# LayerNorm loaded in two halves through GpSimd's queue, with its statistics as one contiguous broadcast load

## The chip, the cores and the metric

The kernel runs on all 8 cores of one Trainium2 chip as one launch. Each core has its own engines: TensorE (PE, matrix products; PEld is its weight load), VectorE (DVE), ScalarE (ACT), GpSimd (POOL) and SyncE (SP). SyncE does no arithmetic here: it issues DMAs. GpSimd issues DMAs too, and does a few element-wise steps. The cores don't talk to each other. The metric is the device time in microseconds of the slowest core.

## The reference, cut to what matters

Four layers of a streaming encoder. Each layer computes h = RMSNorm(x), z = h @ w_in, three head groups from the columns of z, and x + concat(groups) @ w_out. The change touches group A, a convolution with a LayerNorm over its 512 channels per frame:

```python
u = a_val * jax.nn.sigmoid(a_glu)
conv_in = jnp.concatenate([conv_left, u], axis=1)
c = causal_dwconv(conv_in, conv_w, conv_b)            # width 31, 512 channels
c = jax.nn.silu(layer_norm(c, conv_ln_g, conv_ln_b))  # mean and variance over the 512 channels
c = c @ w_pw + b_pw                                   # the pointwise projection
y_a = c * jax.nn.silu(a_gate)
```

Group B is a banded attention in blocks of 64 frames, and group C an attention into 256 memory tokens. Both run on the same engines beside group A.

## The kernel before

**Tiling.** Each core owns 1024 prompt frames of one of the two sequences, with up to 512 frames of history recomputed, and 16 sample frames. Channels lie on the 128 partitions, frames along the free axis. In layer l group A has `conv_len(l) - 4` columns of 8 frames each (182, 166, 150 and 134 for l = 0 to 3), the last two of which are the sample's 16 frames.

**Order.** `make_plan` gives every piece of work an event with a due time; the sorted list is the plan, and each engine walks it in order and skips what is not its own. So every engine and both DMA queues have a fixed order, written by these numbers, and an instruction that waits holds up all that stands behind it on its engine. Main events are the projections `("p", l, m, i)` (output chunk m of `w_in`, frame tile i, 16 matmuls each) and `("o", l, m, i)` (the output projection). Attention items (`S` scores, `T` DMA transpose on SyncE, `AV` product) are spread between them. Weights (`w`) come through GpSimd's queue into a ring of six buffers; the load for a unit waits until TensorE is done with the unit six before it.

**LayerNorm's path.** The convolution's result lies with 16 channels x 8 phases on the partitions. `Sa` stores it from `cst` to the DRAM tensor `cd` (SyncE) and `Sp` sums it and its square over the channels in PSUM. `LS`, `La` and `Lb` make mean and reciprocal deviation in `lst`, 8 partitions wide, and `Lb` stores them to the DRAM tensor `ld` (SyncE, five DMAs). Then four quarters k = 0 to 3 of the frames follow. For each, `LR` (SyncE) loads four channel blocks c of `cd` (128x8x44 elements in layer 0) and two statistics rows from `ld`, each read once for each of the 128 partitions. `L1` (VectorE, L1613 and L1615) multiplies and subtracts on all four channel blocks at once, `LT` (ScalarE L1305 and L1307, VectorE L1622) makes the swish of one channel block into `cbb`, and `PW` (TensorE L1132, VectorE L1633) is the pointwise projection and the product with the gate. All four quarters use the same buffers in `za`, so `LR` of quarter k waits for the last `LT` of quarter k-1. Quarter 3 is two columns wider, for the sample: those two columns lie behind four unused ones, and come in DMAs of their own (L899, L904, 128x8x2 elements). `PW` of quarter 3 stands before the last projections of the gates, and the loads of the residual x (`ol`, L919) stand behind `LR` of quarter 3 on SyncE.

The steps of `make_plan` that set this order are, in the kernel before:

```python
tn = tl + 7.0                     # tl: due time of LS
te = start[("o", l, 0, 0)] - 8.0
pitch = min((te - (tn + 22)) / 3, 24.0)
for k in range(4):
    t = tn + k * pitch
    at(t, "LR", l, k)
    at(t + 8.0, "L1", l, k)
```

## Time and profile before

| | before |
|---|---|
| median of 3 runs | 2842.14 us (2813.95 to 2845.69) |
| the profiled execution's own time | 2823.83 us |
| its span on the slowest core (core 5) | 2822.3 us |
| spans of the eight cores | 2709.6 to 2822.3 us |
| PE busy | 2325.7 us (82%) |
| DVE, ACT, POOL busy | 1290.3, 1021.7, 272.9 us |

All rows are of core 5. A row of the timeline gives the start and the length in microseconds, the engine, the line of the kernel, output<-input, the count, and in brackets the idle time before it with what ended it. A row of the waits gives who waited for whom: the sum in us, how often, and the longest. A row of a stage table gives the stretch, its length, then the busy time of PE, PEld, DVE, ACT and POOL with the number of instructions, TensorE's granted clock as a share of 2.4 GHz, the DMA engines' share and GB/s.

### The profile page before, as it was taken

To read this page: it belongs to the slowest core of one execution; us is meant where nothing else is said; L and a number is where in the kernel's file an instruction comes from. 1 tells how busy PE (TensorE), PEld (TensorE's weight loads), DVE (VectorE), ACT (ScalarE), POOL (GpSimd) and SP (SyncE) were. 2 spreads that over 40 slices of the span, in tenths; PEclk is the share of its full clock that TensorE was granted. 3 is DMA by queue.
4 is the path that set the end of the run, shared out by engine and by line. 5 is a ranking of instruction groups with operands and counts; after the bars stand their busy time and mean duration, and the time that the engine had idled before them with its cause. 6 is when DMAs were issued, how large, how long until landed. Compare 5 with 4: busy or idle time off the path is not lost.

```text
span 2822.3 us, 47372 instructions; the slowest of 8 cores (2709.6 to 2822.3 us)
## 1 busy us (share of the span) xinstructions
PE 2325.7 (82%) x15104; PEld 1341.1 (48%) x15104; DVE 1290.3 (46%) x2907; ACT 1021.7 (36%) x2966; POOL 272.9 (10%) x414
## 2 busy tenths in 40 slices
PE   4898987848999988868399999978499878877596
PEld 3454543414545555534155555544255555544364
DVE  5333764523353347645234435755234424755335
ACT  6443444312332444433134244443134233433133
POOL 1000110000002001100000200100000300100003
PEclk9999998979999999989699999999799999989798
DMA  8467565443765676655187677754377587654375
GB/s 232 89 95 106 107 112 83 68 69 69 202 179 102 102 120 110 103 78 77 25 196 191 131 118 125 122 93 75 54 178 196 113 97 122 119 95 69 70 153 162
DMA packets 415376, 325.06 MB, mean 115 GB/s; under 512 B 301472, under 2 KB 364320, under 8 KB 412576
## 3 DMA queue, kind: packets, MB, share of 16 engines
q0 software_dynamic: 40672, 136.38, 31.3%
q1 hardware_dynamic: 374464, 185.65, 29.1%
q8 instruction: 129, 2.11, 0.3%
q14 instruction: 111, 0.91, 0.1%
HBM read 355.67 MB, written 61.81 MB: 148 GB/s over the span
## 4 chain that ended last, share of the span: by engine, by line
PE 54%; DMA 15%; DVE 11%; ACT 8%; issue 7%; SPq 4%; DVEq 0%; POOL 0%; ACTq 0%; POOLq 0%
PE ps L981 27%; PE ps L1148 9%; PE ps L1153 9%; DMA za<-ld 6%; DMA hx<-hx 4%; DMA ud<-za 2%; ACT hx L1247 2%; SPq L897 2%; DVE hx L1550 2%; DVE negm L1529 2%; ACT th L1305 1%; DMA za<-ud 1%; PE ps L1107 1%; PE ps L1132 1%; PE ps L1041 1%
## 5 line engine op out<-in xcount | busy, mean ns | idle before, releaser
L981 PE MATMUL ps<-hx,ring 128*128 128x512 bf16 (+9 forms) x7328 | 1391.4, 348 | 97.2 <-DVE gt L1447 69.0
L981 PEld LDWEIGHTS ps<-hx,ring 128*128 128x128 bf16 x7328 | 718.5, 100 | 678.0 <-issue 158.0
L1247 ACT ACTIVATE hx<-ps,negm 128x192 bf16<-128x192 f32 x608 | 250.1, 417 | 471.1 <-DVE negm L1529 470.9
L1148 PE MATMUL ps<-gy,ring 128*128 128x448 bf16 (+4 forms) x1536 | 306.5, 334 | 0.0
L1153 PE MATMUL ps<-gy,ring 128*128 128x512 bf16 (+6 forms) x1536 | 300.3, 337 | 1.8 <-DVE gt L1447 1.8
L1529 DVE TENSOR_REDUCE negm<-ps 128x2 f32<-128x386 f32 (+1 forms) x308 | 168.9, 551 | 200.0 <-PE ps L1048 199.8
L1641 DVE TENSOR_TENSOR za<-ps,za 128x512 f32<-128x512 f32 (+6 forms) x192 | 112.3, 585 | 306.3 <-PE ps L1153 302.4
L1148 PEld LDWEIGHTS ps<-gy,ring 128*128 128x128 bf16 x1536 | 148.0, 97 | 116.3
L1153 PEld LDWEIGHTS ps<-gy,ring 128*128 128x128 bf16 x1536 | 143.6, 98 | 117.1 <-issue 5.6
L1320 ACT ACTIVATE hx<-za,par 128x448 bf16<-128x448 f32 (+4 forms) x144 | 94.2, 654 | 275.8 <-DVE za L1641 275.8
L1225 ACT ACTIVATE th<-ps 128x512 f32<-128x512 f32 (+6 forms) x192 | 97.7, 510 | 246.3 <-PE ps L981 244.8
L719 POOL DMA_DIRECT2D ring<-w_in_r x151 | 81.2, 539 | 1092.3 <-PE ps L981 877.7
L1132 PE MATMUL ps<-za,zb 128*128 128x352 bf16 (+7 forms) x256 | 54.0, 359 | 157.0 <-DVE za L1622 145.6
L1447 DVE SCALAR_TENSOR_TENSOR gt<-th,ps 128x320 bf16<-128x320 f32 (+6 forms) x144 | 83.5, 580 | 197.8 <-ACT th L1225 197.7
L1041 PE MATMUL ps<-biasP_s,identb 128*128 128x386 bf16 x304 | 101.6, 334 | 57.1 <-ACT hx L1247 54.4
L1550 DVE TENSOR_SCALAR hx<-hx,rec 128x192 bf16<-128x192 bf16 (+1 forms) x616 | 117.9, 265 | 9.5 <-DVE rec L1544 0.7
L1247 ACT ACTIVATION_READ_ACCUMULATOR hx<-ps,negm 128x1 f32 x608 | 120.2, 198 | 0.0
L1209 ACT ACTIVATE gy<-ps 128x448 bf16<-128x448 f32 (+4 forms) x96 | 48.7, 508 | 175.6 <-PE ps L981 175.5
L1132 PEld LDWEIGHTS ps<-za,zb 128*128 128x128 bf16 x256 | 26.8, 112 | 178.9 <-issue 166.1
L1650 DVE TENSOR_TENSOR za<-za 128x320 f32<-128x320 f32 (+6 forms) x180 | 108.2, 601 | 5.0 <-ACT za L1331 4.6
L1276 ACT ACTIVATE zb<-ps,mneg 128x256 bf16<-128x256 f32 (+1 forms) x168 | 78.0, 471 | 83.1 <-DVE mneg L1557 83.0
L1613 DVE TENSOR_TENSOR za<-za 128x1408 f32<-128x1408 f32 (+7 forms) x16 | 23.0, 1437 | 181.1 <-DMA za<-ld 181.1
(180 smaller groups left out, 2513.9 us busy)
## 6 DMA issues: line engine op xcount, KB each, us to landing
ring<-w_in_r POOLq DMA_DIRECT2D x152, 512.0 KB, 7.0
ring<-w_out_r POOLq DMA_DIRECT2D x64, 512.0 KB, 6.5
ring<-w_mkv_r POOLq DMA_DIRECT2D x32, 512.0 KB, 7.4
xscr<-za SPq DMA_DIRECT2D x48, 256.0 KB, 3.0
xscr<-za SPq DMA_DIRECT2D x48, 232.0 KB, 6.6
za<-xb SPq DMA_DIRECT2D x8, 1024.0 KB, 12.9
za<-xscr SPq DMA_DIRECT2D x32, 256.0 KB, 6.3
za<-xscr SPq DMA_DIRECT2D x32, 232.0 KB, 5.0
```

The lines of the kernel that those rows point to most:

```text
L981: mm = e.matmul(ps[:, 0:n], lhsT=wt[:, 128 * k:128 * k + 128], rhs=hT[:, k, t0:t0 + n], start=k == 0, stop=k == KC - 1)
L1041: e.matmul(ps[:, 0:386], lhsT=identb[:], rhs=biasP[:, j, :], start=True, stop=False)
L1132: mm = e.matmul(ps[:, 0:n2], lhsT=wpw[:, m, 128 * c:128 * c + 128], rhs=cbb_of(l, k)[:, c, :], start=c == 0, stop=c == 3)
L1148: e.matmul(ps[:, 0:nm], lhsT=w, rhs=y, start=False, stop=False)
L1153: mm = e.matmul(ps[:, 0:n], lhsT=w, rhs=y, start=k == 0, stop=k == KC - 1)
L1225: e.activation(out=t[:, 0:n], in_=ps[:, 0:n], func=AF.Tanh, scale=0.5).then_inc(th_set, 1)
L1247: x = e.activation(out=P[b][:, o:o + 192], in_=ps[:, 1 + 192 * kv:193 + 192 * kv], func=AF.Exp, bias=negm[b][:, q:q + 1], scale=1.0, accum ...
L1320: e.activation(out=hT[:, m, t0:t0 + n], in_=x[:, 0:n], func=AF.Copy, scale=par[(l + 1) % 2][:, m:m + 1])
L1529: e.tensor_reduce(out=m, in_=sc, axis=AX, op=ALU.max, negate=True).then_inc(s_max, 1)
L1550: x = e.tensor_scalar(out=p, in0=p, scalar1=rec[a % 2][:, q:q + 1], scalar2=None, op0=ALU.mult)
L1641: e.tensor_tensor(out=x[:, 0:n], in0=ps[:, 0:n], in1=x[:, 0:n], op=ALU.add).then_inc(ps_done(ev), 1)
L1650: e.tensor_tensor(out=acc[:, a0:a0 + n], in0=acc[:, a0:a0 + n], in1=sqt[r % 2][:, 0:n], op=ALU.add).then_inc(acc_add, 1)
```

## The change

LayerNorm's input is loaded in two halves instead of four quarters. Each half is four DMAs, one for each channel block c, of 88 columns (half 0 of layer 0) or 94 (half 1: six more, since the four unused columns are now loaded and computed too, so the separate two-column DMAs are gone). The statistics are stored with two DMAs instead of five and loaded with one DMA for each half, whose source is one contiguous run for each partition. All of these DMAs (`Lb`, `LR`, and the new event `Lr` for the statistics) move from SyncE's queue to GpSimd's. `LR` of half 0 no longer waits for the statistics; only `Lr` does. `L1` is done for one channel block at a time, 16 instructions a layer instead of 8. `LT` and `PW` stay in quarters, with `cbb` in two buffers; for quarter 3 `PW` writes its last 16 frames with an instruction of its own. `LR` of half 1 waits for the `LT` of quarter 1 of its channel block. Due times move: `LT` and `PW` of quarter 1 come at most 16 us after those of quarter 0 and those of quarter 3 at most 16 us after quarter 2's. The first five loads of x in each layer now wait for the last `LT` of the layer.

```diff
         at(tl + 2.0, "La", l)
-        at(tl + 6.0, "Lb", l)
-        tn = tl + 7.0
-        te = start[("o", l, 0, 0)] - 8.0
-        pitch = min((te - (tn + 22)) / 3, 24.0)
+        at(tl + 4.0, "Lb", l)
+        for c in range(4):
+            at(tl + 0.5 + 0.01 * c, "LR", l, 0, c)
+        at(tl + 4.1, "Lr", l, 0)
+        tn = tl + 13.0
+        f = min((start[("o", l, 0, 0)] - 8.0 - tn) / 86.0, 1.0)
+        t_of = [tn + 4.0, tn + 4.0 + 16.0 * f, tn + 56.0 * f, tn + 72.0 * f]
+        for c in range(4):
+            at(tn + 1.5 * c, "L1", l, 0, c)
+            at(t_of[1] + 5.0 + 0.01 * c, "LR", l, 1, c)
+            at(tn + 51.0 * f + 1.5 * c, "L1", l, 1, c)
+        at(t_of[1] + 5.1, "Lr", l, 1)
         for k in range(4):
-            t = tn + k * pitch
-            at(t, "LR", l, k)
-            at(t + 8.0, "L1", l, k)
             for c in range(4):
-                at(t + 11.5 + 1.2 * c, "LT", l, k, c)
-                at(max(t + 18.0, end[("p", l, 11, 2)] + 1.0) + 1.2 * c, "PW", l, k, c)
+                at(t_of[k] + 1.2 * c, "LT", l, k, c)
+                at(max(t_of[k] + 6.5, end[("p", l, 11, 2)] + 1.0) + 1.2 * c, "PW", l, k, c)
         oseq = [ev for ev in seq_o(l)]
...
         return at(za, 11072, 4 * n, BF16).rearrange("p (k g t) -> p k g t", k=2, g=2)
+    def quarter(l):
+        return (conv_len(l) - 10) // 4
+
     def ln_width(l, k):
-        return (conv_len(l) - 10) // 4 + (2 if k == 3 else 0)
-
-    def lnx_of(l, k):
-        w = ln_width(l, k)
-        return at(za, 11072, 32 * w, F32).rearrange("p (c h t) -> p c h t", c=4, h=8)
+        return quarter(l) + (6 if k == 3 else 0)
+
+    def half_width(l, hf):
+        return 2 * quarter(l) + 6 * hf
+
+    def lnx_of(l, hf):
+        w = half_width(l, hf)
+        return at(za, 0, 32 * half_width(l, 1), F32).rearrange("p (c x) -> p c x", c=4)[:, :, 0:8 * w].rearrange("p c (h t) -> p c h t", h=8)
+
+    def lnq_of(l, k):
+        o = quarter(l) * (k % 2)
+        return lnx_of(l, k // 2)[:, :, :, o:o + ln_width(l, k)]
+
+    def rows_of_ln(l, hf):
+        return at(za, 12032, 16 * half_width(l, hf), F32)
     def cbb_of(l, k):
         w = ln_width(l, k)
-        return at(za, 16960, 32 * w, BF16).rearrange("p (c t) -> p c t", c=4)
-
-    def rows_of_ln(l, k):
-        w = ln_width(l, k)
-        return at(za, 19904, 16 * w, F32).rearrange("p (k h t) -> p k h t", k=2, h=8)
+        return at(za, 18048 + 3200 * (k % 2), 32 * w, BF16).rearrange("p (c t) -> p c t", c=4)
     sem = lambda name: es.enter_context(nc.semaphore(name))
...
                     e.dma_start(out=wpw, in_=w_pw_d[l].rearrange("p (m f) -> p m f", m=4)).then_inc(wpw_land, 16)
+                elif kind == "Lb":
+                    l = ev[1]
+                    n = conv_len(l) - 4
+                    e.wait_ge(ls_mr, l + 1)
+                    w = 2 * quarter(l)
+                    e.dma_start(out=ld[l][0:16 * w].rearrange("(k h t) -> h k t", k=2, h=8), in_=lst[:, :, 0:w]).then_inc(ld_st, 16)
+                    e.dma_start(out=ld[l][16 * w:16 * n].rearrange("(k h t) -> h k t", k=2, h=8), in_=lst[:, :, w:n]).then_inc(ld_st, 16)
+                elif kind == "LR":
+                    _, l, hf, c = ev
+                    if hf == 0 and c == 0:
+                        full(e, ("LS", l))
+                        last = r_no[("CV", l, 15)] + 1
+                        e.wait_ge(cst_st[0], ring_uses(0, last))
+                        e.wait_ge(cst_st[1], ring_uses(1, last))
+                    elif hf == 1:
+                        e.wait_ge(cbb_set, 16 * l + 5 + c)
+                    w = 2 * quarter(l)
+                    src = cd[l].rearrange("(c p h) t -> p c h t", c=4, h=8)[:, c, :, w * hf:w * hf + half_width(l, hf)]
+                    e.dma_start(out=lnx_of(l, hf)[:, c], in_=src).then_inc(lx_land[c], 16)
+                elif kind == "Lr":
+                    _, l, hf = ev
+                    w = 2 * quarter(l)
+                    if hf == 0:
+                        full(e, ("LS", l))
+                        e.wait_ge(u_st[0], 32 * (l + 1))
+                        e.wait_ge(u_st[1], 32 * (l + 1))
+                        e.wait_ge(ld_st, 32 * (l + 1))
+                        src = ld[l][0:16 * w]
+                    else:
+                        e.wait_ge(ln_sub, 8 * l + 4)
+                        src = ld[l][16 * w:16 * (conv_len(l) - 4)]
+                    e.dma_start(out=rows_of_ln(l, hf), in_=src.unsqueeze(0).to_broadcast([128, 16 * half_width(l, hf)])).then_inc(lr_land, 16)
                 elif kind == "Sa":
...
                                 in_=cst[r % 2][:, 0:2 * n].rearrange("p (g t) -> p g t", g=2)).then_inc(cst_st[r % 2], 16)
-                elif kind == "Lb":
-                    l = ev[1]
-                    n = conv_len(l) - 4
-                    e.wait_ge(ls_mr, l + 1)
...
-                    e.dma_start(out=ld[l][64 * w:64 * w + 32].rearrange("(k h t) -> h k t", k=2, h=8), in_=lst[:, :, n - 2:n]).then_inc(ld_st, 16)
-                elif kind == "LR":
-                    _, l, k = ev
-                    n = conv_len(l) - 4
-                    if k == 0:
-                        full(e, ("LS", l))
-                        e.wait_ge(u_st[0], 32 * (l + 1))
-                        e.wait_ge(u_st[1], 32 * (l + 1))
-                        last = r_no[("CV", l, 15)] + 1
-                        e.wait_ge(cst_st[0], ring_uses(0, last))
-                        e.wait_ge(cst_st[1], ring_uses(1, last))
-                        full(e, ("MA", l, "s"))
-                        e.wait_ge(ld_st, 80 * (l + 1))
-                    else:
-                        e.wait_ge(cbb_set, 16 * l + 4 * k)
-                    w = ln_width(l, 0)
-                    src = cd[l].rearrange("(c p h) t -> p c h t", c=4, h=8)
-                    stat = ld[l][16 * w * k:16 * w * k + 16 * w].rearrange("(k h t) -> k h t", k=2, h=8)
-                    for c in range(4):
-                        e.dma_start(out=lnx_of(l, k)[:, c, :, 0:w], in_=src[:, c, :, w * k:w * k + w]).then_inc(ln_land, 16)
-                        if k == 3:
-                            e.dma_start(out=lnx_of(l, k)[:, c, :, w:w + 2], in_=src[:, c, :, n - 2:n]).then_inc(ln_land, 16)
-                    for r in range(2):
-                        e.dma_start(out=rows_of_ln(l, k)[:, r, :, 0:w], in_=stat[r].unsqueeze(0).to_broadcast([128, 8, w])).then_inc(ln_land, 16)
-                        if k == 3:
-                            tail = ld[l][64 * w + 16 * r:64 * w + 16 * r + 16].rearrange("(h t) -> h t", h=8)
-                            e.dma_start(out=rows_of_ln(l, k)[:, r, :, w:w + 2], in_=tail.unsqueeze(0).to_broadcast([128, 8, 2])).then_inc(ln_land, 16)
                 elif kind == "ol":
...
                     if n_in == 0:
-                        full(e, ("CV", l, 15))
-                    if n_in == 5:
                         e.wait_ge(cbb_set, 16 * (l + 1))
...
                     e.wait_ge(der_set, l + 1)
-                    e.wait_ge(ln_sub, 4 * l + k + 1)
-                    x = lnx_of(l, k)[:, c].rearrange("p h t -> p (h t)")
-                    e.activation(out=t[:, 0:n2], in_=x, func=AF.Tanh, bias=d[:, 4 + c:5 + c], scale=d[:, c:c + 1]).then_inc(th_set, 1)
+                    e.wait_ge(ln_sub, 8 * l + 4 * (k // 2) + c + 1)
+                    x = lnq_of(l, k)[:, c]
+                    e.activation(out=t[:, 0:n2].rearrange("p (h t) -> p h t", h=8), in_=x, func=AF.Tanh, bias=d[:, 4 + c:5 + c], scale=d[:, c:c + 1]).then_inc(th_set, 1)
                     e.wait_ge(th_set, ths_no[ev] + 1)
...
                 elif kind == "L1":
-                    _, l, k = ev
-                    w = ln_width(l, k)
-                    e.wait_ge(ln_land, 480 * l + (96 * (k + 1) if k < 3 else 480))
-                    x = lnx_of(l, k).rearrange("p c h t -> p c (h t)")
-                    r = rows_of_ln(l, k).rearrange("p k h t -> p k (h t)")
-                    e.tensor_tensor(out=x, in0=x, in1=r[:, 1, :].unsqueeze(1).to_broadcast([128, 4, 8 * w]), op=ALU.mult).then_inc(ln_mul, 1)
-                    e.wait_ge(ln_mul, 4 * l + k + 1)
-                    e.tensor_tensor(out=x, in0=x, in1=r[:, 0, :].unsqueeze(1).to_broadcast([128, 4, 8 * w]), op=ALU.subtract).then_inc(ln_sub, 1)
+                    _, l, hf, c = ev
+                    n8 = 8 * half_width(l, hf)
+                    e.wait_ge(lx_land[c], 16 * (2 * l + hf + 1))
+                    e.wait_ge(lr_land, 16 * (2 * l + hf + 1))
+                    x = lnx_of(l, hf)[:, c].rearrange("p h t -> p (h t)")
+                    r = rows_of_ln(l, hf)
+                    e.tensor_tensor(out=x, in0=x, in1=r[:, n8:2 * n8], op=ALU.mult).then_inc(ln_mul, 1)
+                    e.wait_ge(ln_mul, 8 * l + 4 * hf + c + 1)
+                    e.tensor_tensor(out=x, in0=x, in1=r[:, 0:n8], op=ALU.subtract).then_inc(ln_sub, 1)
                 elif kind == "LT":
                     _, l, k, c = ev
                     w = ln_width(l, k)
-                    if c == 0 and k > 0:
-                        full(e, ("PW", l, k - 1, 3))
+                    if c == 0 and k >= 2:
+                        full(e, ("PW", l, k - 2, 3))
                     e.wait_ge(ln_v, lt_no[ev] + 1)
                     e.scalar_tensor_tensor(out=cbb_of(l, k)[:, c, :].rearrange("p (t h) -> p t h", h=8), in0=th[th_no[ev] % 2][:, 0:8 * w].rearrange("p (h t) -> p t h", h=8),
-                                           scalar=1.0, in1=lnx_of(l, k)[:, c].rearrange("p h t -> p t h"), op0=ALU.add, op1=ALU.mult).then_inc(cbb_set, 1)
+                                           scalar=1.0, in1=lnq_of(l, k)[:, c].rearrange("p h t -> p t h"), op0=ALU.add, op1=ALU.mult).then_inc(cbb_set, 1)
                 elif kind == "PW":
                     _, l, k, m = ev
-                    n = 8 * ln_width(l, k)
+                    n = 8 * quarter(l)
                     bh = der[l % 2][:, 16 + m:17 + m]
                     for i in range(3):
                         freed(e, ("p", l, 8 + m, i))
                     ps = full(e, ev)
-                    c0 = 128 * l + 8 * ln_width(l, 0) * k
+                    c0 = 128 * l + n * k
                     y = gA[:, m, c0:c0 + n]
-                    e.scalar_tensor_tensor(out=y, in0=ps[:, 0:n], scalar=bh, in1=y, op0=ALU.add, op1=ALU.mult).then_inc(ps_done(ev), 1)
+                    x = e.scalar_tensor_tensor(out=y, in0=ps[:, 0:n], scalar=bh, in1=y, op0=ALU.add, op1=ALU.mult)
+                    if k == 3:
+                        y = gA[:, m, c0 + n:c0 + n + 16]
+                        x = e.scalar_tensor_tensor(out=y, in0=ps[:, n + 32:n + 48], scalar=bh, in1=y, op0=ALU.add, op1=ALU.mult)
+                    x.then_inc(ps_done(ev), 1)
                 elif kind == "o":
```

On SyncE's queue in layer 0 of the kernel before these DMAs stand one behind the other, from the store of the statistics to the loads of quarter 1 (`ld`, `cd`: the DRAM tensors; `lst`, `za`: SBUF; L819 are the attention's transposes):

```order
L877 DMA ld<-lst 8x2x44 [waits ls_mr]
L877 DMA ld<-lst 8x2x44 x3
L878 DMA ld<-lst 8x2x2
L897 DMA za<-cd 128x8x44 [waits ps_full7,u_st0,u_st1,cst_st0,cst_st1,ps_full6,ld_st]
L897 DMA za<-cd 128x8x44 x3
L901 DMA za<-ld 128x352 x2
L819 DMA_TRANSPOSE hx<-hx 128x12x128 [waits ps_full6,p_norm] x2
L897 DMA za<-cd 128x8x44 [waits cbb_set]
```

After the change the same place on SyncE goes from transpose to transpose, and then to the loads of x:

```order
L865 DMA_TRANSPOSE hx<-hx 128x12x128 [waits ps_full6,p_norm] x3
L929 DMA za<-xT 128x448 [waits cbb_set]
L929 DMA za<-xT 128x512
```

All of LayerNorm's DMAs have left it. On GpSimd's queue the weights stood alone there in the kernel before (L719 the ring, L761 the pointwise weights; L771 the last casts of `Sa`):

```order
L771 CAST za<-cst 128x364 [waits sq_read,ps_free5] x2
L719 DMA ring<-w_in_r 128x2048 [waits ps_full1] x2
L761 DMA zb<-w_pw_r 128x2048 [waits ps_full6,ps_full5]
L719 DMA ring<-w_in_r 128x2048 [waits ps_full1] x6
L719 DMA ring<-w_in_r 128x2048 [waits ps_full2]
L719 DMA ring<-w_out_r 128x2048 [waits ps_full0]
```

With the change the same queue reads:

```order
L733 DMA ring<-w_in_r 128x2048 [waits ps_full1]
L794 DMA za<-cd 128x8x88 [waits ps_full7,cst_st0,cst_st1]
L794 DMA za<-cd 128x8x88 x3
L781 DMA ld<-lst 8x2x88 [waits ls_mr]
L782 DMA ld<-lst 8x2x94
L807 DMA za<-ld 128x1408 [waits ps_full7,u_st0,u_st1,ld_st]
L733 DMA ring<-w_in_r 128x2048 [waits ps_full1]
L775 DMA zb<-w_pw_r 128x2048 [waits ps_full6,ps_full5]
L733 DMA ring<-w_in_r 128x2048 [waits ps_full1] x3
L794 DMA za<-cd 128x8x94 [waits cbb_set] x4
L807 DMA za<-ld 128x1504 [waits ln_sub]
L733 DMA ring<-w_in_r 128x2048 [waits ps_full1] x3
```

The first half's loads stand ahead of the store of the statistics, and the second half's between weight loads.

## Rows read from the trace of the kernel before

**Rows 1.** The page: span and busy time of each engine.

```profile
span 2822.3 us, 47372 instructions; the slowest of 8 cores (2709.6 to 2822.3 us)
PE 2325.7 (82%) x15104; PEld 1341.1 (48%) x15104; DVE 1290.3 (46%) x2907; ACT 1021.7 (36%) x2966; POOL 272.9 (10%) x414
```

**Rows 2.** Busy time by stage: four LayerNorm stretches, and two others for comparison.

```profile
446.00:660.00 214.00, 133.80 (x665) 65.72 (x666) 89.74 (x203) 61.11 (x168) 5.27 (x10) 0.81 0.40 64
660.00:1196.00 536.00, 499.50 (x3108) 272.08 (x3106) 248.85 (x560) 197.36 (x581) 59.32 (x88) 0.98 0.66 129
1196.00:1400.00 204.00, 124.67 (x671) 66.61 (x672) 81.96 (x185) 57.06 (x154) 5.28 (x10) 0.82 0.41 62
1870.00:2050.00 180.00, 115.10 (x676) 64.15 (x675) 75.24 (x173) 51.18 (x137) 5.27 (x10) 0.83 0.40 67
2510.00:2680.00 170.00, 110.69 (x697) 70.27 (x696) 71.88 (x181) 48.85 (x131) 6.29 (x12) 0.83 0.42 71
2680.00:2822.00 142.00, 118.74 (x895) 78.87 (x892) 66.07 (x108) 50.28 (x103) 29.87 (x23) 0.92 0.62 158
```

**Rows 3.** PE's waits in the four LayerNorm stretches, layer 0 first.

```profile
PE ps L1132 <- DVE za L1622: 64.3, 4, 41.7
PE ps L1067 <- DMA hx<-hx: 7.4, 1, 7.4
...
PE ps L981 <- DVE gt L1447: 41.2, 1, 41.2
PE ps L1132 <- DVE za L1622: 13.1, 4, 6.2
...
PE ps L1132 <- DVE za L1622: 47.5, 4, 38.5
...
PE ps L981 <- DVE gt L1447: 25.7, 2, 24.7
PE ps L1132 <- DVE za L1622: 20.7, 4, 8.7
```

**Rows 4.** Timeline of PE right behind quarter 3's stall in layers 1 and 3.

```profile
1392.83 3.52 PE L1132 MATMUL ps<-za,zb 128*128 128x336 bf16 x12 [2.40 <-DVE za L1622]
...
2666.10 3.17 PE L1132 MATMUL ps<-za,zb 128*128 128x272 bf16 x12 [2.37 <-DVE za L1622]
```

**Rows 5.** The chain that ended last, in order of time, layer 0's quarter 3.

```profile
584.82 47.08 DMA za<-ld
```

**Rows 6.** Timeline of SyncE's queue in layer 0 at the end of quarter 3's loads.

```profile
584.82 15.73 SPq L904 DMA_DIRECT2D za<-ld  x1
600.65 27.31 SPq L919 DMA_DIRECT2D za<-xT  x5
```

**Rows 7.** Timeline of DVE in layer 0: sums there, statistics ready, quarter 0 used.

```profile
437.34 0.33 DVE L1595 COPY lst<-ps 8x182 f32<-8x182 f32 x1
...
448.07 0.33 DVE L1606 TENSOR_TENSOR lst<-lst 8x182 f32<-8x182 f32 x1
...
471.22 1.62 DVE L1613 TENSOR_TENSOR za<-za 128x1408 f32<-128x1408 f32 x1 [10.51 <-DMA za<-ld]
```

**Rows 8.** DVE by shape: L1613's waits for quarter 0 in layers 1 to 3.

```profile
L1613 DVE TENSOR_TENSOR za<-za 128x1280 f32<-128x1280 f32 x3 | 4.5, 1486 | 14.6 <-DMA za<-ld 14.6
L1613 DVE TENSOR_TENSOR za<-za 128x1152 f32<-128x1152 f32 x3 | 4.1, 1352 | 5.6 <-DMA za<-ld 5.6
L1613 DVE TENSOR_TENSOR za<-za 128x1024 f32<-128x1024 f32 x3 | 3.7, 1220 | 6.0 <-DMA za<-ld 6.0
```

**Rows 9.** DMA issues: KB each, median us from issue to landing (layer 0; two-column loads).

```profile
za<-ld SPq DMA_DIRECT2D x8, 176.0 KB, 6.7
...
za<-ld SPq DMA_DIRECT2D x8, 8.0 KB, 27.5
```

**Rows 10.** Chain in order of time: a store of statistics; GpSimd's DMAs of pointwise weights.

```profile
2517.41 5.10 DMA ld<-lst
...
L761 POOL DMA_DIRECT2D zb<-w_pw_r x4: 527/527/528, 455.5 to 2505.4; - x4
```

11 lines of the change are left out of this document (4 added, 7 removed).

## The prediction

> **What bounds the kernel now.** I read the page first. The span is 2822.3 us, PE is busy for 82% of it, while no other engine is busy for half the time [rows 1]. So TensorE's work sets the floor of 2326 us, and what can be won lies in its idle time. The stage table shows where that is. Each layer has one stretch, from the end of the convolution's statistics to just past the last quarter of LayerNorm, in which PE is busy for only 60 to 65%: 133.8 of 214 us, 124.7 of 204, 115.1 of 180 and 110.7 of 170 [rows 2]. That is 80.2 + 79.3 + 64.9 + 59.3 = 284 us of the 496 us that PE is idle. In these stretches the granted clock is 0.81 to 0.83 of 2.4 GHz; it is 0.98 in the stage that is 93% busy, and 0.92 in the last one, which is 84% busy [rows 2]. So an idle stretch is paid twice, by itself and by slower matmuls around it.
>
> The waits of PE inside these stretches name the cause. The pointwise projection (L1132) waits for the last swish product (L1622) 16 times, for 64.3 + 13.1 + 47.5 + 20.7 = 145.6 us. In layers 1 and 3 a projection (L981) waits for a gate product (L1447), 41.2 and 24.7 us at the longest [rows 3]. Those two are the same stall seen through another instruction: VectorE stands in L1613 for the last quarter's load, and the gate product is queued behind it. The last quarter costs 41.7, 41.2 + 2.4, 38.5 and 24.7 + 2.4 us, 150.9 us in all [rows 3, 4]. The chain shows what it waits for: the last statistics load of quarter 3 takes 47.08 us from issue to landing [rows 5], and SyncE's queue is held for 15.73 us just to issue that DMA [rows 6]. It is one of the two-column DMAs (8.0 KB each), whose median landing is 27.5 us, where the statistics load of a whole quarter, 176 KB, lands in 6.7 us [rows 9]. So the stall belongs to the many tiny pieces, not to the bytes.
>
> The first quarter costs too: VectorE waits 10.5, 14.6, 5.6 and 6.0 us for it [rows 7, 8].
>
> **The change, part by part.**
>
> Two-column DMAs gone. All 24 of them (six a layer) disappear; the half's DMAs take the six columns along. The last quarter's data then comes with half 1, whose loads are issued after the swish of quarter 1. The order of TensorE has 11 projections of 16 matmuls between quarter 1 and quarter 2 in layer 0, at 16 x 499.5/3108 = 2.6 us each in an undisturbed stage [rows 2], 28 us without the attention between them, against five DMAs of about 7 us. So this load is hidden by projections and attention, and quarters 2 and 3 wait for no DMA. What remains is the wait of an ordinary quarter, for the chain tanh, affine step and product of four channel blocks. The twelve L1132 waits that are not last ones give its size: (145.6 - 41.7 - 2.4 - 38.5 - 2.4) / 12 = 60.6 / 12 = 5.1 us [rows 3, 4]. Gain: 150.9 - 4 x 5.1 = 130.7 us.
>
> First half. Before, the statistics are ready at 448.4 us and the first multiply starts at 471.2 [rows 7]: 22.8 us for five stores, six loads and their landing, all on one queue. After, the loads of `cd` are issued without waiting for the statistics, so only two stores and one load lie on the path. I take 0.5 us for GpSimd to issue (527 ns for a DMA of 128 rows), 4 us for the store (5.1 us at the most seen), 0.5 us again [rows 10], and 8 us for 704 KB, which I set a little above the 6.7 us of the 176 KB load [rows 9]. That gives 448.4 + 13 = 461.4 us, 9.8 us earlier. Of the four waits this takes min(9.8, wait): 9.8 + 9.8 + 5.6 + 6.0 = 31.2 us. Bounds: nothing, if the issue is slow (below), and all 36.7 us.
>
> SyncE's queue. LayerNorm's loads stood ahead of the attention's transposes, and PE waited 7.4 us for one of these in layer 0 [rows 3]. I count no gain beyond the 31 us, since the waits follow one another on the same path.
>
> Middle quarters. Quarter 1 moves closer to quarter 0 (5 projections between them instead of 8 in layer 0), but needs no load and has a second `cbb` buffer. I count 0, with 5 us either way for each.
>
> Added work. L1 has eight instructions more for each layer, and quarter 3 has four more small products; an instruction of 166 to 182 elements takes 0.33 us [rows 7], so twelve are at most 4 us a layer, on an engine busy for 42% of the stretch [rows 2]. It is hidden; uncovered it would be 16 us in all.
>
> Loads of x. Before, the five loads were issued from 600.7 us over 27 us [rows 6], covered by the stall. Now they wait for the last swish, with 13, 8, 4 and 5 projections of 2.6 us still to come before the output projection. Even the shortest cover, some 10 us, suffices for loads of the size of rows 9 that no longer queue behind tiny pieces; without it each layer would lose that landing, under 7 us.
>
> Clock. Idle falls by 130.7 + 31.2 = 162 us, so about 30 us stay in each stretch, and PE is then busy for 134 / (134 + 30) = 82% in layer 0. The stage at 84% ran at 0.92 [rows 2]; I take 0.91. Busy time shrinks by 133.8 x (1 - 0.81/0.91) = 14.7, then 12.3, 10.1 and 9.7: 46.8 us. Bounds: 0 if the waits stay spread out, 70 if the clock reaches 0.98.
>
> Sum: 162 + 47 = 209 us off the profiled execution's own 2823.8 us gives 2615. The median of the runs is 18 us above that execution; the stalls that vary from core to core are those that go, so I keep 2615.
>
> **GpSimd's queue.** This is the part without a row: the trace has no GpSimd DMA of 1024 short pieces. From below, one costs 0.53 us, as all do [rows 10]. From above I scale by the rows: 8 x 0.53 = 4.2 us. Four of these stand ahead of the stores of the statistics, so 16.9 us must pass after the last convolution store. They can start once the sums are there, at 437.7 us [rows 7], and end at 454.6, 6.2 us after the statistics are ready. The first half would then come 3.6 instead of 9.8 us earlier, 6.2 + 6.2 + 2.0 + 2.4 = 17 us less in all, about 25 with the clock. I take the low end, since SyncE's queue issued DMAs of as many pieces within the 22.8 us above. The 527 ns of GpSimd's DMAs beside VectorE's bf16 work are steady [rows 10].
>
> The Trainium skill, page "SBUF — State Buffer", section "SBUF: two separate sides", speaks against moving DMAs here: a GpSimd DMA of some 620 ns took about 3100 ns under a VectorE copy, since its descriptors could not be written. By it the four loads and two stores of the first half would take 19 us to issue, its gain would be gone, and the sum would be about 2650. In this trace the rule does not show: the minimum and maximum of the pointwise weights' DMA are 527 and 528 ns.
>
> **The rivals.**
> 1. Forecast, 2575 to 2660: chance 0.52.
> 2. Slow issue on GpSimd, with the first half late: 2640 to 2680. For it: an unseen shape, four of them ahead of the store. Chance 0.15.
> 3. The swish chain becomes the bound. Two quarters are close together and VectorE and ScalarE lose the pauses in which attention caught up. If each of the 16 quarter waits is 10 us instead of 5, that is 80 us more: 2695. Chance 0.14.
> 4. Nearly all waits go, since L1 is finished before the swish: 2615 - 16 x 5 = 2535, at 2500 with the clock. Chance 0.08.
> 5. The change doesn't do what it says: reading one run 128 times is as slow as the two-column loads. If the first half's statistics land in 47 instead of 8 us, 39 x 4 = 156 us come back, and the clock's 47: 2615 + 203 = 2818. Against it: the 176 KB rows read one run 128 times as well, in 6.7 us [rows 9]. Chance 0.06.
> 6. Slower: GpSimd's queue holds the weights up. Three weight loads stand behind half 1's loads. The ring's six buffers hold 6 x 3 x 2.6 = 47 us of work, and 52 us are won in a layer, so the queue must stay blocked for some 100 us, 20 us for each of the five DMAs, five times my upper bound. Then 2880. Chance 0.05.
>
> **How the numbers follow.** The predicted time is the likeliest case, 2615 us. Cases 1 to 3 hold 0.81 and reach from 2575 to 2695; with part of case 4 the range is 2545 to 2700. A measurement of this kernel tells about 2% from no change, that is 2785 us and below. Faster than that are cases 1 to 4: 0.89, and a little of 5: 0.90. Within 2%: 0.06. Slower: 0.04.
>
> **What would show it.** In the changed kernel's profile no wait of PE in these stretches should exceed 15 us, DVE's waits for `za<-ld` should sum to under 20 us, and the clock there should be 0.88 or more. GpSimd's DMAs of `cd` should take 0.5 to 1.5 us each; at 4 us or more case 2 holds. PE's sixteen waits for L1622's successor should come to about 80 us; 150 us would mean case 3. The prediction is wrong as a whole if a landing of 30 us or a wait for weights (`ring`) appears in the stretch.

## The result and the profile after

The changed kernel takes 0.9375 of the time of the kernel before, with a 95% interval of 0.9245 to 0.9505, so it is 5 to 7.5% faster. Its profiled execution took 2643.27 us against 2823.83, which is 180.6 us less; the forecast was 209 us less, 2615 us. The ratio rests on three executions, of 2643.27, 2651.28 and 2659.45 us. The median of the first four runs is 2786.49 us, because in three of them the four cores of one half of the chip ran at a lower TensorE clock; such executions are left out of every ratio and comparison here, and e7's timeline is read from a core of the other half. Where a median would mislead, the profiled execution is given instead.

The page of the changed kernel, answering [rows 1]:

```profile
span 2641.4 us, 47392 instructions; the slowest of 8 cores (2595.9 to 2641.4 us)
PE 2311.9 (88%) x15104; PEld 1338.9 (51%) x15104; DVE 1304.4 (49%) x2955; ACT 1023.5 (39%) x2966; POOL 309.9 (12%) x462
```

PE's busy time has hardly moved, 2325.7 to 2311.9 us. So of the 180.9 us of span that went, 167.1 us are idle time. To see where, the next two tables cut both executions at events that each layer has: from the copy of the LayerNorm sums on VectorE to the first matmul of the output projection. First the kernel before (columns as in [rows 2], the mean granted clock after POOL's column), then the changed one.

```profile
437.34:686.44 249.10, 167.00 (x837) 81.83 (x836) 101.46 (x229) 71.46 (x189) 7.38 (x14) 0.84 0.39 63
1188.43:1416.74 228.31, 148.12 (x802) 78.82 (x801) 92.25 (x213) 63.82 (x167) 7.39 (x14) 0.84 0.43 65
1861.82:2059.27 197.45, 130.72 (x772) 72.58 (x769) 82.62 (x199) 58.10 (x154) 7.38 (x14) 0.84 0.43 71
2503.89:2679.35 175.46, 116.15 (x742) 73.99 (x741) 74.10 (x188) 52.73 (x139) 6.86 (x13) 0.83 0.43 72
sum 850.32, PE 561.99 PEld 307.22 DVE 350.43 ACT 246.11 POOL 29.02; mean PE 140.50 PEld 76.80 DVE 87.61 ACT 61.53 POOL 7.25
```

```profile
432.24:626.10 193.86, 163.06 (x838) 80.96 (x837) 105.59 (x241) 71.75 (x189) 13.39 (x23) 0.92 0.41 81
1138.23:1312.99 174.76, 143.80 (x800) 77.38 (x798) 94.18 (x225) 64.39 (x167) 13.86 (x23) 0.93 0.43 83
1757.75:1916.08 158.33, 131.94 (x772) 74.45 (x769) 85.48 (x211) 58.83 (x154) 16.64 (x27) 0.91 0.48 90
2359.07:2497.66 138.59, 110.47 (x744) 72.00 (x743) 76.24 (x199) 52.91 (x139) 16.33 (x25) 0.93 0.46 92
sum 665.54, PE 549.26 PEld 304.79 DVE 361.49 ACT 247.87 POOL 60.23; mean PE 137.32 PEld 76.20 DVE 90.37 ACT 61.97 POOL 15.06
```

The four stretches lose 850.3 - 665.5 = 184.8 us, and the rest of the program gains 3.9 us (1972.0 to 1975.9). Inside the stretches the idle time falls from 850.3 - 562.0 = 288.3 us to 665.5 - 549.3 = 116.2 us, by 172 us. The busy time falls by 12.7 us only, although the mean granted clock rises from 0.84 to 0.92.

What PE waits for now, over the whole execution, answering [rows 3] (waited for: us in total, times, longest us):

```profile
PE ps L1142 <- DVE za L1633: 77.6, 15, 9.8
PE ps L1077 <- DMA hx<-hx: 50.5, 12, 12.3
...
PE ps L1142 <- ACT gy L1271: 12.0, 2, 9.6
```

No wait of 25 to 42 us is left. L1142 is the pointwise projection and L1633 the last swish product (L1132 and L1622 before). The projection's sixteen groups, one for each quarter of each layer, wait 87.2 us: fifteen times for L1633 (77.6 us) and once for L1271 (9.6 us). The two of layer 0's second half stand in PE's timeline, answering [rows 4] (in brackets the idle time before the row and what ended it):

```profile
507.58 3.30 PE L991 MATMUL ps<-hx,ring 128*128 128x464 bf16 x16
...
556.53 1.33 PE L1142 MATMUL ps<-za,zb 128*128 128x352 bf16 x4 [8.03 <-DVE za L1633]
...
579.72 1.49 PE L1142 MATMUL ps<-za,zb 128*128 128x400 bf16 x4 [4.48 <-DVE za L1633]
581.00 4.02 PE L991 MATMUL ps<-hx,ring 128*128 128x464 bf16 x16
...
589.24 0.84 PE L1142 MATMUL ps<-za,zb 128*128 128x400 bf16 x4
```

The last quarter of layer 0, which cost 41.7 us, costs 4.48 us. The rows around it price a fall of the clock. The granted clock is 0.50, the lower level of 1.2 GHz, over the four matmuls right after the wait, and 1.00, the full 2.4 GHz, from 589 us on. Four matmuls right after the wait take 1.49 us where the same four take 0.84 us ten us later, and the next sixteen take 4.02 us where sixteen of the same shape at full clock take 3.30 us. So this wait costs 0.65 + 0.72 = 1.4 us beyond itself.

The first half in layer 0, answering [rows 7]: first GpSimd's timeline, then VectorE's.

```profile
428.35 3.56 POOL L794 DMA_DIRECT2D za<-cd  x4 [2.64 <-DMA cd<-cst]
443.95 0.60 POOL L781 DMA_DIRECT2D ld<-lst  x1 [12.04 <-DVE lst L1616]
444.55 0.57 POOL L782 DMA_DIRECT2D ld<-lst  x1
448.38 0.59 POOL L807 DMA_DIRECT2D za<-ld  x1 [3.26 <-DMA ld<-lst]
```

```profile
432.24 0.33 DVE L1605 COPY lst<-ps 8x182 f32<-8x182 f32 x1
...
442.96 0.33 DVE L1616 TENSOR_TENSOR lst<-lst 8x182 f32<-8x182 f32 x1
...
453.63 0.89 DVE L1624 TENSOR_TENSOR za<-za 128x704 f32<-128x704 f32 x1
```

From the start of the last statistics step (L1616) to that of the first multiply (L1624) it is 10.7 us, where it was 471.22 - 448.07 = 23.1 us, and VectorE doesn't wait: no row of its waits names `za<-ld` or `za<-cd`. The four loads of `cd` were issued before the sums were even there. All 32 of them take about the same to issue (columns: duration min/median/max, ns), and the landings answer to [rows 9]:

```profile
L794 POOL DMA_DIRECT2D za<-cd x32: 882/894/964, 428.3 to 2422.2; - x32
```

```profile
za<-cd POOLq DMA_DIRECT2D x4, 352.0 KB, 7.0
...
za<-ld POOLq DMA_DIRECT2D x1, 704.0 KB, 5.2
```

What the earlier first half gives TensorE isn't found at the pointwise projection. In the kernel before, VectorE stood in L1613 for the first quarter's load, and the attention's steps stood behind it. Layer 1 shows it, VectorE first (L1041 is the attention's product that waits for an exponential):

```profile
1222.96 1.49 DVE L1613 TENSOR_TENSOR za<-za 128x1280 f32<-128x1280 f32 x1 [14.60 <-DMA za<-ld]
```

```profile
1228.80 0.48 PE L1041 MATMUL ps<-biasP_s,identb 128*128 128x386 bf16 x1 [17.56 <-ACT hx L1247]
```

In layers 0 and 3 PE waited 7.41 and 10.08 us for an attention transpose, which stood behind the same loads on SyncE's queue. The longest wait for the attention ahead of each layer's first pointwise projection was 7.41, 17.56, 7.69 and 10.08 us, 42.7 in all, and is 3.06, 3.21, 2.12 and 1.83 us now, 10.2 in all. The first quarter's own waits for the swish went the other way, from 23.5 to 29.2 us.

### The profile page after: what moved, and what is told of

Read it like the earlier page. It is cut to its first block, busy times and chain, and to the rows that moved or that the text cites. A ratio compares the mean times of both kernels' runs of the same rounds, so it can differ in the third digit from the quotient of the medians.

```text
span 2641.4 us, 47392 instructions; the slowest of 8 cores (2595.9 to 2641.4 us)
## 1 busy us (share of the span) xinstructions
PE 2311.9 (88%) x15104; PEld 1338.9 (51%) x15104; DVE 1304.4 (49%) x2955; ACT 1023.5 (39%) x2966; POOL 309.9 (12%) x462
## 4 chain that ended last, share of the span: by engine, by line
PE 61%; DVE 12%; ACT 9%; DMA 8%; issue 7%; SPq 1%; DVEq 0%; POOL 0%; ACTq 0%; POOLq 0%
PE ps L991 32%; PE ps L1158 10%; PE ps L1163 10%; DMA hx<-hx 5%; ACT hx L1257 2%; DVE hx L1560 2%; DVE negm L1539 2%; DMA ud<-za 2%; PE ps L1142 1%; PE ps L1117 1%; ACT th L1315 1%; PE ps L1005 1%; PE ps L1051 1%; DMA za<-ud 1%; ACT th L1235 1%
## 5 line engine op out<-in xcount | busy, mean ns | idle before, releaser
L991 PE MATMUL ps<-hx,ring 128*128 128x512 bf16 (+9 forms) x7328 | 1371.6, 344 | 27.4 <-DVE hx L1396 16.6
L1142 PE MATMUL ps<-za,zb 128*128 128x352 bf16 (+7 forms) x256 | 56.1, 362 | 95.6 <-DVE za L1633 77.6
L1051 PE MATMUL ps<-biasP_s,identb 128*128 128x386 bf16 x304 | 101.1, 332 | 35.9 <-ACT hx L1257 33.3
L1521 DVE TENSOR_TENSOR za<-maskJ_s,wc 128x1280 bf16<-128x1280 bf16 x64 | 95.2, 1488 | 0.3 <-issue 0.3
L1341 ACT ACTIVATE za<-za 128x320 f32<-128x320 f32 (+6 forms) x180 | 95.2, 529 | 0.0
```

The lines of the kernel that those rows point to most:

```text
L991: mm = e.matmul(ps[:, 0:n], lhsT=wt[:, 128 * k:128 * k + 128], rhs=hT[:, k, t0:t0 + n], start=k == 0, stop=k == KC - 1)
L1051: e.matmul(ps[:, 0:386], lhsT=identb[:], rhs=biasP[:, j, :], start=True, stop=False)
L1341: e.activation(out=sqt[r % 2][:, 0:n], in_=x[:, 0:n], func=AF.Square).then_inc(xo_sq, 1)
L1521: e.tensor_tensor(out=toe[gp % 2], in0=maskJ[:].unsqueeze(1).unsqueeze(3).to_broadcast([128, 10, 16, 8]), in1=w.unsqueeze(2).to_broadcast( ...
```

## The experiments

Two theories stood first. By the forecast, the stall belonged to the many tiny pieces of the two-column loads, and the gain to their going, whatever the queue. Its rivals gave the gain to the halves, to the contiguous statistics load, or to GpSimd's queue. The runs below first divide the change, and then, since the division gave a surprise, the stall itself.

**The two-column loads folded in, nothing else (e1).** The kernel before, in quarters and on SyncE, with quarter 3 six columns wider.

```diff
-        return (conv_len(l) - 10) // 4 + (2 if k == 3 else 0)
+        return (conv_len(l) - 10) // 4 + (6 if k == 3 else 0)
...
-                        if k == 3:
-                            e.dma_start(out=lnx_of(l, k)[:, c, :, w:w + 2], in_=src[:, c, :, n - 2:n]).then_inc(ln_land, 16)
...
-                        if k == 3:
-                            tail = ld[l][64 * w + 16 * r:64 * w + 16 * r + 16].rearrange("(h t) -> h t", h=8)
-                            e.dma_start(out=rows_of_ln(l, k)[:, r, :, w:w + 2], in_=tail.unsqueeze(0).to_broadcast([128, 8, 2])).then_inc(ln_land, 16)
```

> The kernel before, in quarters and on SyncE's queue as it was; only the two-column DMAs are gone: quarter 3 is six columns wider and is loaded whole. If the tiny pieces alone made the last stall (theory), the last quarter's waits of PE fall from 150.9 us to about 20 and the execution from 2824 to about 2690 us (2670 to 2710), the rest of the changed kernel's gain (some 45 us) coming from the first half's earlier start. If quarter 3 is late because it competes with weights and loads of x, or because of its place on the queue (rival), the time stays above 2780 us.

Measured: 2671.48 us, ratio 0.9526 [0.9449, 0.9602]. This alone is 153 us of the profiled 180.6 (2823.83 - 2670.35). The last quarter's waits of PE, 150.9 us before, are 5.21, 3.11, 2.99 and 1.54 us now, 12.9 in all. VectorE waits for a quarter's load in four places only, all of them a layer's first quarter:

```profile
PE ps L1133 <- DVE za L1623: 76.5, 16, 11.0
```

```profile
DVE za L1614 <- DMA za<-ld: 23.4, 4, 9.5
```

So three of the change's four parts (halves, the contiguous load, GpSimd) share what is left. That is 27 us between the profiled executions and 18 us between the means of all executions (with the two of a_again below), with overlapping intervals of the two ratios; these waits of 23.4 us for the first quarter are about its size.

**Only the statistics folded in (e2), only `cd` folded in (e3).** Quarter 3 is as wide as in e1, but e2 still loads the last two columns of `cd` with DMAs of their own, and e3 those of the statistics. In e3 they are read where they lie in the stored run. The two edits, on top of e1's width:

```diff
-                            e.dma_start(out=lnx_of(l, k)[:, c, :, w:w + 2], in_=src[:, c, :, n - 2:n]).then_inc(ln_land, 16)
+                            e.dma_start(out=lnx_of(l, k)[:, c, :, wc_:wk], in_=src[:, c, :, n - 2:n]).then_inc(ln_land, 16)
```

```diff
-                            tail = ld[l][64 * w + 16 * r:64 * w + 16 * r + 16].rearrange("(h t) -> h t", h=8)
-                            e.dma_start(out=rows_of_ln(l, k)[:, r, :, w:w + 2], in_=tail.unsqueeze(0).to_broadcast([128, 8, 2])).then_inc(ln_land, 16)
+                            e.dma_start(out=rows_of_ln(l, k)[:, r, :, ws_:wk], in_=stat[r][:, ws_:wk].unsqueeze(0).to_broadcast([128, 8, 2])).then_inc(ln_land, 16)
```

> As the run before, but the four two-column loads of the convolution's result stay (1024 pieces of 8 bytes each, all from different addresses); only the two of the statistics are folded. Theory: the slow ones are the statistics tails, which read the same 64 bytes once for each of 128 partitions, so this is within 15 us of the fully folded kernel, about 2700 us. Rival: any piece of 8 bytes is slow, then about two thirds of the tiny pieces are still there and the time is 2770 or more.

> The mirror: the statistics keep their two two-column loads (2 x 1024 pieces of 8 bytes), the convolution's result is folded. Theory (same address read over and over is slow): the stall stays, 2800 to 2825 us. Rival (number of tiny pieces): a third of the pieces is left, about 2740 us.

Measured: e2 2686.45 us, ratio 0.9576 [0.95, 0.9652]; e3 2708.32 us, ratio 0.9654 [0.9577, 0.9731]. Both keep most of the gain, which the theory of tiny pieces can't have: e2 still has sixteen of the 24 DMAs of tiny pieces and is within 15 us of e1, and e3 still makes the same 1024 reads of 8 bytes in each of its eight statistics DMAs. But e3 missed both of its expectations, 2800 to 2825 us if the repeated address is slow and about 2740 us if the number of pieces is. Its difference to before is that the eight places of 8 bytes lie 152 to 200 bytes apart, the length of a stored row, where before they lay side by side in 64 bytes. Its DMA issues show the landing at 11.6 us, where it was 27.5 [rows 9]:

```profile
za<-ld SPq DMA_DIRECT2D x8, 8.0 KB, 11.6
```

**Where the pieces lie (e5, e6).** e5 is e3 with one more store, so that the same eight DMAs read their pieces from one run again, as before. e6 is the kernel before, with every DMA, count and size as it was; only the sixteen 8-byte pieces of the statistics' last two columns are stored 256 bytes apart. First e5's edit to e3, then e6's to the kernel before.

```diff
+                    e.dma_start(out=ld[l][16 * n:16 * n + 32].rearrange("(k h t) -> h k t", k=2, h=8), in_=lst[:, :, n - 2:n]).then_inc(ld_st, 16)
...
-                            e.dma_start(out=rows_of_ln(l, k)[:, r, :, ws_:wk], in_=stat[r][:, ws_:wk].unsqueeze(0).to_broadcast([128, 8, 2])).then_inc(ln_land, 16)
+                            e.dma_start(out=rows_of_ln(l, k)[:, r, :, ws_:wk], in_=ld[l][16 * n + 16 * r:16 * n + 16 * r + 16].rearrange("(h t) -> h t", h=8).unsqueeze(0).to_broadcast([128, 8, 2])).then_inc(ln_land, 16)
```

```diff
-                    e.dma_start(out=ld[l][64 * w:64 * w + 32].rearrange("(k h t) -> h k t", k=2, h=8), in_=lst[:, :, n - 2:n]).then_inc(ld_st, 16)
+                    e.dma_start(out=ld[l][64 * w:64 * w + 1024].rearrange("(k h t) -> h k t", k=2, h=8)[:, :, 0:2], in_=lst[:, :, n - 2:n]).then_inc(ld_st, 16)
...
-                            tail = ld[l][64 * w + 16 * r:64 * w + 16 * r + 16].rearrange("(h t) -> h t", h=8)
+                            tail = ld[l][64 * w + 512 * r:64 * w + 512 * r + 512].rearrange("(h t) -> h t", h=8)[:, 0:2]
```

> The kernel with the convolution's result folded (e3_fold_cd), but its two statistics tails read from a place of their own, as in the kernel before: all 2 x 1024 pieces of 8 bytes come from one run of 128 bytes, 64 for each DMA; in e3_fold_cd they came from 8 places 200 bytes apart. Theory A (one small run read 1024 times is what is slow): the landing goes from 11.6 us back to some 27 us and the time from 2708 to 2780 or more. Theory B (the stall comes from the number of tiny pieces in the queue, and the two kinds add up to more than their sum): it stays at 2695 to 2725 us.

> The kernel before with all its two-column DMAs; only the 16 pieces of statistics lie 256 bytes apart in DRAM instead of side by side. Theory A: the tails land in some 12 us instead of 27 and the time falls to about 2720 us. Theory B: nothing changes, 2800 to 2825 us.

Measured: e5 0.9995 [0.9948, 1.0042], no gain at all; e6 0.9547 [0.9449, 0.9645], profiled span 2684.7 us. The DMA issues of e5, then of e6 (its two-column loads of `cd` and of the statistics), and how e6's two-column statistics DMAs are held in SyncE's queue (duration min/median/max, ns; before, one was held for 15.73 us [rows 6]):

```profile
za<-ld SPq DMA_DIRECT2D x8, 8.0 KB, 30.9
```

```profile
za<-cd SPq DMA_DIRECT2D x16, 8.0 KB, 4.1
...
za<-ld SPq DMA_DIRECT2D x8, 8.0 KB, 5.8
```

```profile
L904 SPq DMA_DIRECT2D za<-ld x8: 860/1644/3186, 590.5 to 2512.3; - x8
```

And VectorE's waits for the statistics, in e5 and in e6:

```profile
DVE za L1615 <- DMA za<-ld: 173.9, 8, 42.5
```

```profile
DVE za L1613 <- DMA za<-ld: 43.7, 8, 11.4
```

So the place decides. The same DMAs of the same pieces land in 27.5 to 30.9 us (median) out of one 64-byte run, in 11.6 us out of places 152 to 200 bytes apart, and in 5.8 us out of places 256 bytes apart, half of what e6 was expected to take. The two-column loads of `cd` are as small, have as many pieces, and never were slow (4.1 us here, 4.2 before). The cause is that 1024 reads go to one short stretch of DRAM. VectorE's waits for the last quarters, 144.3 us before, are 18.8 us in e6. An edit of three lines in the kernel before (the third makes room in the DRAM tensor) is worth 4.5%, most of what the whole change brings. The Trainium skill, page "DMA: Bandwidth & Descriptors", section "Rules for kernel authors", advises coalescing many small transfers into one; here e6 takes nearly all of the stall away without coalescing anything, and what coalescing adds to that, e1 against e6, is 16 us of span (2668.8 and 2684.7), less than their intervals can tell.

**The queue (e4).** The changed kernel with all of LayerNorm's DMAs issued from SyncE, at the same places of the order (the three blocks `Lb`, `LR` and `Lr` moved word for word).

```diff
-                elif kind == "Lb":
-                    l = ev[1]
-                    n = conv_len(l) - 4
-                    e.wait_ge(ls_mr, l + 1)
...
+                elif kind == "Lb":
+                    l = ev[1]
+                    n = conv_len(l) - 4
+                    e.wait_ge(ls_mr, l + 1)
...
```

> The changed kernel with all of LayerNorm's DMAs issued from SyncE's queue again, at the same due times, nothing else changed. Theory: the queue is worth little, since issue costs 0.9 us or less for each DMA on either, but the loads of half 1 wait in front of the attention's transposes: 2650 to 2690 us against 2643. Rival 1: the queue is what helps, by freeing SyncE: 2720 or more. Rival 2: GpSimd's issue is the slower one: 2630 or less.

Measured: 2667.48 us, ratio 0.9506 [0.943, 0.9582], beside 0.9375 [0.9245, 0.9505] for the changed kernel. VectorE waits 1.9 us for `za<-ld`. The intervals overlap. The move is worth 24 us by the two profiled executions (2643.27 and 2667.0), but all the executions took 2663.17 to 2667.48 us here and 2643.27 to 2666.99 us in the changed kernel (with the two of a_again below), 12 us apart in the mean, so a gain isn't shown. Where one could come from is seen in layer 2, where PE waits 13.01 us for a transpose that stands right behind the first half's four loads on SyncE; in the changed kernel that wait is 0.28 us. The Trainium skill says on the same page, section "Issuing engines are not separate DMA queues", that DMAs from different engines run on the same 16 DMA engines and only the issuing time is saved; these 12 us don't speak against it.

**The reads of one run put back, hidden (e8).** The changed kernel, with the last two columns of half 1 loaded by DMAs of their own, those of the statistics out of one run, from GpSimd. The rest of half 1's statistics comes in two loads of eight pieces for each partition instead of one contiguous run. If the slow landing only matters where it is waited for, this must cost nothing, since the forecast counted 28 us of projections over half 1's load.

```diff
-                    e.dma_start(out=lnx_of(l, hf)[:, c], in_=src).then_inc(lx_land[c], 16)
+                    e.dma_start(out=lnx_of(l, hf)[:, c, :, 0:wa], in_=src[:, :, 0:wa]).then_inc(lx_land[c], 16)
+                    if hf:
+                        e.dma_start(out=lnx_of(l, hf)[:, c, :, wa:wk], in_=src[:, :, wa:wk]).then_inc(lx_land[c], 16)
...
+                            e.dma_start(out=dst[:, r, :, 0:wk - 2], in_=sr[r][:, 0:wk - 2].unsqueeze(0).to_broadcast([128, 8, wk - 2])).then_inc(lr_land, 16)
+                            tail = ld[l][16 * n + 16 * r:16 * n + 16 * r + 16].rearrange("(h t) -> h t", h=8)
+                            e.dma_start(out=dst[:, r, :, wk - 2:wk], in_=tail.unsqueeze(0).to_broadcast([128, 8, 2])).then_inc(lr_land, 16)
```

> The changed kernel with the two-column DMAs put back in half 1 (four of the convolution's result, two of the statistics from a run of their own, all on GpSimd's queue). Theory: the tiny pieces are as slow as before, with landings of 25 us or more, but half 1 is issued well ahead, so that most of it is hidden: 2650 to 2700 us. Rival: the cover is short, the stall is back: 2750 or more.

Measured: 2767.29 us, ratio 0.9803 [0.9744, 0.9862]. Most of the gain is gone, though VectorE waits only 6.6 us for `za<-ld`. So the expected 2650 to 2700 us were missed; the time is the rival's (2750 or more), its reason isn't. The wait has moved to a bystander. L1092 (L1077 in the changed kernel) is the attention's product whose operand comes by DMA transpose, from SyncE's queue:

```profile
PE ps L1092 <- DMA hx<-hx: 171.8, 17, 33.8
```

```profile
569.66 0.59 PE L1092 MATMUL ps<-hx 128*128 128x512 bf16 x1 [33.79 <-DMA hx<-hx]
```

It was 50.5 us in the changed kernel. GpSimd issued the four statistics DMAs of this half from 518.04 to 521.58 us; a transpose issued on SyncE at 529.12 us took 40.30 us to land, where the longest of the changed kernel took 21.6 us (a row of the chain that ended last, in order of time):

```profile
529.12 40.30 DMA hx<-hx
```

So the slow reads hold up DMAs of another queue, issued for something else. The two-column loads of `cd`, which came back too, land in 4.6 us (median), those of the statistics in 24.9; that the latter alone do the harm is not shown, since no run puts them back without the others. Before, PE waited only 62.3 us for such transposes; TensorE and VectorE stood still for the last quarter then anyway, which may have hidden the harm.

**The first half's early loads (e10).** The changed kernel, in which the first half's loads of `cd` wait for the statistics, as before. The kernel a_again is the changed kernel itself, run once more on the same chip as e10 and e9.

```diff
+                        e.wait_ge(ls_mr, l + 1)
```

> The changed kernel, but the loads of cd for half 0 wait for the statistics' store, as all did before; the statistics load still comes first to land, the four loads of cd stand behind it. Theory (the loads ahead of the statistics are worth little, since their 352 KB land in 4 to 7 us and the issue takes 0.9 us each): VectorE waits for the first half's cd by up to 4 x 0.9 + 3 us in each layer, 0 to 25 us in all, 2645 to 2675 us. Rival (the early loads are what gives the first half its 31 us): 2680 us or more, with VectorE waiting over 8 us for za<-cd in each layer.

> The changed kernel itself again, to stand on one chip with the two variants of this call. Every theory: about 2650 us, 0.935 to 0.950 of the kernel before; PE's waits for L1633 at L1142 between 75 and 100 us.

Measured: e10 0.9509 [0.9448, 0.9569], profiled 2690.72 us; a_again profiled 2645.97 us. They took 2678.36 and 2690.72 against 2645.97 and 2666.99 us, 28 us apart in the mean. The expectation had the order wrong: the four loads stand ahead of the statistics' stores in GpSimd's queue, and so the statistics are late, not `cd`. GpSimd's timeline, and VectorE's wait:

```profile
458.45 3.55 POOL L795 DMA_DIRECT2D za<-cd  x4 [18.27 <-DVE lst L1617]
461.99 0.60 POOL L781 DMA_DIRECT2D ld<-lst  x1
462.59 0.57 POOL L782 DMA_DIRECT2D ld<-lst  x1
470.64 0.59 POOL L808 DMA_DIRECT2D za<-ld  x1 [7.48 <-DMA ld<-lst]
```

```profile
DVE za L1625 <- DMA za<-ld: 27.5, 4, 8.5
```

Counted from the ready statistics, the stores are issued 3.6 us later, and GpSimd waits 7.48 us for them to land instead of 3.26, behind the four loads. VectorE waits 27.5 us in the four layers, about what the time shows. Neither theory had this size at this place. It fits the forecast's 31 us for the first half; with two executions on each side, 12 and 21 us apart, it doesn't measure them.

**The clock and the waits that are left (e7, e9).** e7 fills the last quarter's stall in the kernel before with matmuls whose result nobody reads (165, 165, 150 and 95 of them), so that TensorE stays at full clock; it does work that the reference doesn't ask for.

```diff
+                        if k == 3:
+                            freed(e, ("LS", l))
+                            for q in range((165, 165, 150, 95)[l]):
+                                e.matmul(psb[7][:, 0:512], lhsT=identb[:], rhs=hT[:, q % 16, 576:1088], start=True, stop=True)
```

> The kernel before, with 165, 165, 150 and 95 matmuls of 512 columns on data that nobody uses in front of the last quarter's pointwise projection (into bank 7, which nobody holds then), so that TensorE is busy through most of the stall and its clock stays up. Theory A (the idle stretch is paid twice, as I reckoned, with 47 us for the slower clock): the matmuls behind the stall run at full speed, and the time falls by 20 to 40 us. Theory B (the low granted clock is mostly that of the idle time itself, and few matmuls run at it): the time changes by less than 10 us.

Measured: ratio 1.0108 [1.0026, 1.019]: neither the 20 to 40 us less of theory A nor the change of under 10 us of theory B, but some 30 us more. As a total it decides nothing: in layers 1 and 3 the stall stands at L981, ahead of the filler, so there the filler is added time. In layer 0 it sits in the right place (timeline of core 1):

```profile
595.53 35.77 PE L1131 MATMUL ps<-hx,identb 128*128 128x512 bf16 x165
637.45 1.39 PE L1136 MATMUL ps<-za,zb 128*128 128x368 bf16 x4 [6.14 <-DVE za L1626]
638.62 5.23 PE L981 MATMUL ps<-hx,ring 128*128 128x448 bf16 x16
```

The filler ran at full clock (granted 1.00 from 590 to 631 us), and after the 6.14 us that remained, sixteen matmuls of 448 columns took 5.23 us, where they take 3.19 us at full clock. The same place in the kernel before, behind the whole stall:

```profile
644.04 1.39 PE L1132 MATMUL ps<-za,zb 128*128 128x368 bf16 x4 [41.68 <-DVE za L1622]
645.22 4.91 PE L981 MATMUL ps<-hx,ring 128*128 128x448 bf16 x16
```

So the same twenty matmuls were as slow behind a wait of 6.14 us as behind one of 41.68, although in e7 TensorE had worked for 36 us without a pause ahead of it. A long stall costs hardly more clock than a short one, then, and cutting a stall to 5 us gives little of it back. That is read from layer 0 alone.

e9 goes at the short waits. In the changed kernel the pointwise projection of each quarter is due 12.0 us after the quarter's time instead of 6.5, so more projections and attention stand ahead of it.

```diff
-                at(max(t_of[k] + 6.5, end[("p", l, 11, 2)] + 1.0) + 1.2 * c, "PW", l, k, c)
+                at(max(t_of[k] + 12.0, end[("p", l, 11, 2)] + 1.0) + 1.2 * c, "PW", l, k, c)
```

> The changed kernel with the pointwise projection of each quarter due 12.0 instead of 6.5 us after the quarter's time in the table that sets TensorE's order, so that about two more projections or pieces of attention stand between one quarter's projection and its swish. Theory (the 5 us left per quarter are the length of the swish chain that nothing covers): the sixteen waits at L1142 shrink from some 87 us to 20 to 50 us, the time falls by 20 to 50 us, to 2600 to 2630 us. Rival (the waits are moved: the output projection, the loads of x or the gates then wait for the later quarters): the waits at L1142 shrink but others grow by as much, 2640 to 2670 us.

Measured: 2629.15 us, ratio 0.9303 [0.9262, 0.9344]; profiled 2626.66 us, 19.3 us less than a_again. It is the fastest kernel of this study: 2621.17 to 2631.64 us, below the 2643.27 to 2666.99 us of the changed kernel's five executions. PE's waits in it, and the sums over the four stretches of a_again and of e9:

```profile
PE ps L1077 <- DMA hx<-hx: 74.0, 14, 14.8
PE ps L1051 <- ACT hx L1257: 60.6, 39, 4.5
PE ps L1142 <- DVE gy L1644: 18.2, 11, 3.0
```

```profile
sum 674.09, PE 543.55 PEld 302.21 DVE 361.03 ACT 246.90 POOL 60.81; mean PE 135.89 PEld 75.55 DVE 90.26 ACT 61.73 POOL 15.20
```

```profile
sum 633.68, PE 542.41 PEld 297.22 DVE 357.67 ACT 245.83 POOL 60.70; mean PE 135.60 PEld 74.30 DVE 89.42 ACT 61.46 POOL 15.18
```

The waits for the swish are nearly gone. The stretches lose 40.4 us, of which the busy time gives 1.1 us and the idle time 39.3; against the first profile of the changed kernel (665.5) it is 31.9 us, since layer 0's stretch was 12 us longer in a_again. Part comes back elsewhere, in the waits for the attention's exponentials (L1051, 32.9 us in a_again) and transposes (L1077, 58.6 us): theory and rival each hold half. Again the busy time gave next to nothing, though the mean granted clock of the four stretches went from 0.89, 0.92, 0.93 and 0.94 to 0.93, 0.96, 0.95 and 0.93.

## Why the forecast came close, and where it missed

- **Last quarter, 130.7 us.** The size was right. Folding alone took 153 us off (e1), 138 of them in the last quarter's own waits, the waits at L1142 came to 87.2 us (sign: about 80), the longest was 9.8 us (sign: none over 15). The reason given was wrong: "So the stall belongs to the many tiny pieces, not to the bytes". It belongs to where the pieces lie; with the pieces kept and spread, the stall is nearly gone (e6). The right number was luck in this: the change happened to take away both. Rival 5 asked whether reading one run 128 times is slow, and the 176 KB rows of [rows 9] answered for long runs only: one of 1.4 KB (176 KB / 128) lands in 6.7 us, one of 5.5 KB in 5.2 us in the changed kernel, but one of 64 bytes, read 128 times in eight pieces, in 27.5 us.
- **First half, 31.2 us.** The size is borne out, its way to TensorE was left open. The way from ready statistics to the multiply was to be 13 us and is 10.3 (453.63 - 442.96 - 0.33), VectorE's waits of 36.7 us for the load are all gone (sign: under 20 us left), and e10 brings 27.5 us of such waits back. The forecast put VectorE's microseconds down as TensorE's without naming a wait of TensorE that would shrink. They came back as shorter waits for the attention, 42.7 to 10.2 us, less 5.7 us more at the first quarter's swish: 27 us. In layers 0 and 3 these were transposes behind the loads on SyncE, so part of this term may be the queue's, for which the forecast counted nothing of its own.
- **The two together** were 162 us of idle time; the stretches lost 172.
- **Clock, 46.8 us.** This is the term that failed, "Busy time shrinks by 133.8 x (1 - 0.81/0.91) = 14.7, then 12.3, 10.1 and 9.7". It measured 12.7 us. The mean granted clock did rise as foretold (0.91 to 0.93, sign: 0.88 or more), so the sign was met and the sum was wrong. The granted clock of a stretch is a mean over its idle time too. Much of the low 0.84 came from the long stalls themselves: over the 41.6 us from 602.40 to 644.00 us the granted clock was 0.56, and not one matmul ran that could have been slow. What a fall costs is the few matmuls behind it: 1.4 us after the wait at 579.72, and for the sixteen matmuls of 448 columns 1.7 us behind the wait of 41.68 us and 2.0 us behind the one of 6.14 us in e7.
- **The sum.** Idle -172 for -162, busy -12.7 for -46.8, the rest +3.9 for 0: -180.8 for -209. The range of 2545 to 2700 us held it, wide enough to hide that a term of 47 us was worth 13.
- **GpSimd's queue.** The low end was right: 0.88 to 0.96 us for each load of 1024 pieces, so case 2 with 4.2 us fell. A GpSimd DMA of that shape is dearer than the 0.53 us of [rows 10], but no dearer beside VectorE's work: the first four were issued in 3.56 us while VectorE ran eight `tensor_scalar` steps of 0.25 us (bf16, 429.30 to 431.28 us). The Trainium skill, page "SBUF — State Buffer", section "SBUF: two separate sides", has a GpSimd DMA of some 620 ns that took some 3100 ns beside a VectorE copy; none of the 32 shows this, and no long copy ran beside the first four.
- **SyncE's queue, 0.** Not shown wrong: moving all DMAs back there costs 12 us in the mean (e4), inside the uncertainty. In the four stretches PE waits for no weights, and over the whole execution once, for 0.7 us (0.8 before), so rival 6 fell.
- **Middle quarters and added work, 0.** L1142's waits are 87.2 / 16 = 5.5 us in the mean against 5.1 us assumed, and VectorE's busy time in the stretches grew by 11.1 us, with no wait of PE that shows it.

## What to carry to other kernels

When a broadcast load reads a few bytes many times, look at how the source bytes lie in DRAM before merging DMAs: storing the pieces 256 bytes apart may cure it in a few lines. Ask of a slow transfer whom it delays on other queues, since hiding it did not make it free (e8). When a stalled engine gets its data earlier, name the wait of the bounding engine that shrinks; here it was the attention's, not LayerNorm's. And never price a clock from the mean granted clock of a stretch with long stalls; take the duration of the same matmuls right behind a wait and in the middle of work.

## What was not expected of the hardware

- 1024 reads of 8 bytes out of one 64-byte run of DRAM take 24.9 (e8) to 30.9 us (e5) to land in the median and up to 48.8 us (e5); as many out of places 256 bytes apart take 5.8 us and 9.8 us at most (e6). Why the memory does so stays open: no run tells whether it is the same short stretch or the same part of the memory that counts, only that distance cures it, at 152 to 200 bytes in part (11.6 us, e3).
- While they run, a DMA transpose of another queue takes 40.30 us to land, and TensorE waits 33.8 us for it (e8). Issued from SyncE, they hold the issuing queue too, 15.73 us for one DMA [rows 6] against 3.2 us at most for any of the eight in e6; issued from GpSimd, each is out in 0.93 us at most (e8).
- Behind a wait of 6.14 us, sixteen matmuls took 5.23 instead of 3.19 us, though TensorE had worked for 36 us without a pause just ahead of that wait (e7); behind one of 41.68 us they took 4.91 us.
